# The second prefix tile's norm before the modulation is complete, and later modulation slabs behind the fourth x tile

## The diff under test

The squares, sums, broadcast and products of tile 1 are put ahead of modulation slabs 2 and 3 on TensorE and ahead of the first scaling pass on ScalarE. The norms of tiles 2 and 3 move to a later place in the tiles before them; from tile 4 on the order is as before. On the DMA queues, slabs 4 to 7 (and all that follows on GpSimd's queue) wait until x tile 3 has landed, x tile 2 (and what follows on SyncE's queue, two blocks of 512 KB among it) waits until the value weights have landed, and slabs 4 to 7 are multiplied one tile later than before.

```diff
@@ -142,7 +142,7 @@
         tile_of = lambda k: (k - 1) // 4
         place = {}
         if NPT >= 8:
-            MODS = {0: [4], 1: [5], 2: [6], 3: [7], 5: [8], 6: [9, 10], 7: [11]}
+            MODS = {1: [4], 2: [5], 3: [6], 4: [7], 5: [8], 6: [9, 10], 7: [11]}
         else:
             MODS = {0: [4, 5, 6, 7], NPT - 1: [8, 9, 10, 11]}
 
@@ -497,16 +497,17 @@
 
             e.wait_ge(S("ld_c"), 16 * NCONST)
             e.wait_ge(S("d_sil"), 3)
-            for j in range(2):
-                mod(j)
+            mod(0)
             n1p(0)
-            for j in range(2, 4):
-                mod(j)
+            mod(1)
+            n1p(1)
+            mod(2)
+            mod(3)
 
             for t in range(NPT):
                 if t == 0:
                     e.wait_ge(S("d_wg"), 1)
-                if t + 1 < NPT:
+                if t + 1 < NPT and t >= 3:
                     n1p(t + 1)
                 pz(t)
                 if t > 0:
@@ -517,6 +518,8 @@
                         pgates_c(t)
                         if t == NPT - 1:
                             n1(ni(0), TS)
+                    if b == 0 and t + 1 < NPT and t in (1, 2):
+                        n1p(t + 1)
                     if b == 1:
                         pgates_a(t)
                     if b == 2:
@@ -822,17 +825,19 @@
                 pre_sq(0, b)
             e.wait_ge(S("ld_ck"), 32)
             act(knb[:, :, :, :], knf[:, :].rearrange("p (k d) -> p k d", d=64).unsqueeze(2).to_broadcast([128, 2, 2, 64]), AF.Copy, "a_ckb")
-            pre_rs(0)
-            pre_pass(0, 0, KC)
             for b in range(4):
                 pre_sq(1, b)
+            pre_rs(0)
+            pre_rs(1)
+            pre_pass(0, 0, KC)
 
             for t in range(NPT):
                 nxt, nxt2 = t + 1 < NPT, t + 2 < NPT
-                if nxt:
+                late = t in (1, 2)
+                if nxt and t >= 3:
                     pre_rs(t + 1)
                 pre_g(t)
-                if nxt2:
+                if nxt2 and t >= 3:
                     pre_sq(t + 2, 0)
                     pre_sq(t + 2, 1)
                 if not nxt:
@@ -840,16 +845,22 @@
                     sq1(ni(0), x1v(0), TS)
                 for b in range(4):
                     pre_k(t, b)
+                    if late and nxt and b == 0:
+                        pre_rs(t + 1)
+                    if late and nxt2 and b < 3:
+                        pre_sq(t + 2, b)
                     if b == 1 and not nxt:
                         e.wait_ge(S("ld_xb1"), 16)
                         sq1(ni(1), x1v(1), 128)
                     if b == 3:
                         pre_e(t)
-                    if nxt:
+                    if nxt and not late:
                         pre_pass(t + 1, 2 * b, 2 * b + 2)
+                if late and nxt:
+                    pre_pass(t + 1, 0, KC)
                 if nxt2:
-                    pre_sq(t + 2, 2)
-                    pre_sq(t + 2, 3)
+                    for b in range(0 if t == 0 else 3 if late else 2, 4):
+                        pre_sq(t + 2, b)
 
             rstd1(ni(0), TS)
             rstd1(ni(1), 128)
@@ -1273,7 +1284,10 @@
             for b in range(4):
                 pre_r(0, b)
             for b in range(4):
-                pre_h(0, b)
+                pre_r(1, b)
+            for t in range(2):
+                for b in range(4):
+                    pre_h(t, b)
             e.wait_ge(S("ld_ck"), 32)
             e.wait_ge(S("d_chp"), 1)
             cp(vsw[4][:, :, 0:64], vf[:, :].rearrange("p (k d) -> p k d", d=64), "d_vs")
@@ -1283,29 +1297,43 @@
                 mod_add(j)
             e.wait_ge(S("d_mod"), 4)
             gammas(0, gn1T, 8)
-            for b in range(4):
-                pre_r(1, b)
 
             for t in range(NPT):
                 nxt, nxt2 = t + 1 < NPT, t + 2 < NPT
+                late = t in (1, 2)
                 pre_z(t)
-                if nxt:
+                if nxt and t >= 3:
                     pre_h(t + 1, 0)
                     pre_h(t + 1, 1)
                 if not nxt:
                     r1(ni(0), TS)
+                if nxt and t == 1:
+                    pre_r(2, 2)
+                    pre_r(2, 3)
+                if nxt and t == 2:
+                    pre_r(3, 3)
                 if t > 0:
                     pre_chat(t - 1)
-                if nxt:
+                if nxt and t >= 3:
                     pre_h(t + 1, 2)
                     pre_h(t + 1, 3)
+                if late and nxt:
+                    pre_h(t + 1, 0)
                 pre_nf(t)
-                if nxt2:
+                if nxt2 and t > 0:
                     pre_r(t + 2, 0)
+                if late and nxt:
+                    pre_h(t + 1, 1)
                 pre_m(t)
-                if nxt2:
+                if late and nxt:
+                    pre_h(t + 1, 2)
+                if nxt2 and t >= 3:
                     pre_r(t + 2, 1)
                 pre_g(t)
+                if late and nxt:
+                    pre_h(t + 1, 3)
+                if nxt2 and late:
+                    pre_r(t + 2, 1)
                 if not nxt:
                     e.wait_ge(S("ld_xs"), 16)
                     h1(ni(0), x1v(0), hTk(0), TS)
@@ -1315,12 +1343,17 @@
                 pre_v(t, 1)
                 if not nxt:
                     h1(ni(1), x1v(1), hTk(1), 128)
-                if nxt2:
+                if nxt2 and t > 0:
                     pre_r(t + 2, 2)
                 pre_v(t, 2)
-                if nxt2:
+                if nxt2 and t >= 3:
                     pre_r(t + 2, 3)
                 pre_v(t, 3)
+                if nxt2 and t == 2:
+                    pre_r(t + 2, 3)
+                if nxt2 and t == 0:
+                    pre_r(2, 0)
+                    pre_r(2, 1)
                 for j in MODS.get(t, []):
                     mod_add(j)
 
@@ -1437,6 +1470,7 @@
                 load_wa(j)
             e.dma_start(out=win[:, :, C_K:C_K + 512], in_=wk_d).then_inc(S("ld_wk"), 16)
             e.dma_start(out=win[:, :, C_V:C_V + 512], in_=wv_d).then_inc(S("ld_wv"), 16)
+            e.wait_ge(S("ld_xr1"), 16 * (min(4, NPT) // 2))
             for j in range(4, 8):
                 load_wa(j)
             e.dma_start(out=win[:, :, C_AK:NA], in_=wr_d).then_inc(S("ld_wr"), 16)
@@ -1551,6 +1585,8 @@
                 if t == NPT:
                     break
                 e.wait_ge(S("d_hp"), 4 * (t - 2) + 4)
+                if t == 2:
+                    e.wait_ge(S("ld_wv"), 16)
                 e.dma_start(out=xr[t % 2][:], in_=xp_d[t]).then_inc(S("ld_xr%d" % (t % 2)), 16)
             for t in range(min(2, NMT)):
                 e.wait_ge(S("d_hp"), 4 * (NPT - 2 + t) + 4)
```

## What the kernel has to compute

```python
mod = silu(c) @ w_ada + b_ada            # 6 vectors of 1024: shift1, scale1, gate1, shift2, ...
h   = rmsnorm(x, g_norm1) * (1 + scale1) + shift1
z   = h @ w_in                           # mLSTM q|k|v|o|i|f, window-attention q|k|v
# mLSTM: state C, n, m carried along the sequence; attention over own chunk + 2 previous
x   = x + gate1 * (concat(mlstm, attn) @ w_out)
x   = x + gate2 * (relu(rmsnorm(x)*(1+scale2)+shift2 @ w_up)**2 @ w_down)
```

## Where the time went without the edit

| what | before |
|---|---|
| median time (1859.59 to 1864.88) | 1862.24 us |
| the profiled execution's time / its span | 1860.94 / 1859.3 us |
| TensorE / VectorE / ScalarE busy | 92% / 52% / 44% |
| TensorE busy in 0 to 40 / 40 to 80 / 80 to 120 us | 2.52 / 5.76 / 37.96 us |
| DMA share in the same three stretches | 0.96 / 1.08 / 1.05 |
| granted clock in the same stretches | 1.00 |
| first main step's matmuls begin | 259.70 us |

### One profiled run, no edit

How to read it: one execution, slowest core, us unless ns; L and a number is a source line. 1 busy time by engine, 2 the same in 40 slices (tenths; PEclk the granted TensorE clock), 3 DMA queues, 4 the chain that set the end, 5 groups by cost and what they waited for, 6 DMA issues and landing times.

```text
span 1859.3 us, 38618 instructions; the slowest of 8 cores (1850.6 to 1859.3 us)
## 1 busy us (share of the span) xinstructions
PE 1702.9 (92%) x13649; PEld 981.1 (53%) x13649; DVE 972.1 (52%) x2637; ACT 816.3 (44%) x1532; POOL 97.5 (5%) x180
## 2 busy tenths in 40 slices
PE   0399977887999999999999999999999999999997
PEld 0255545665555555555555555555555555555443
DVE  2377656665555555555555655555556555543210
ACT  2587634544553355335533553355335433442210
POOL 3100011010000000000000000000000000000000
PEclk9999986888999999999999999999999999999999
DMA  9999567697223433343234323422343234224543
GB/s 188 209 216 199 137 110 206 131 208 208 103 103 126 173 103 103 125 171 103 103 125 170 103 103 125 171 103 103 126 170 103 103 125 159 92 92 142 175 157 125
DMA packets 49545, 260.09 MB, mean 140 GB/s; under 512 B 5712, under 2 KB 9712, under 8 KB 25680
## 3 DMA queue, kind: packets, MB, share of 16 engines
q1 hardware_dynamic: 25872, 172.79, 27.4%
q0 software_dynamic: 23488, 84.84, 20.5%
HBM read 260.99 MB, written 34.48 MB: 159 GB/s over the span
## 4 chain that ended last, share of the span: by engine, by line
PE 78%; DVE 6%; ACT 5%; DMA 5%; issue 4%; POOL 0%; DVEq 0%; ACTq 0%; POOLq 0%; SPq 0%
PE psp L461 23%; PE psp L483 22%; PE psp L235 12%; PE psp L317 6%; PE psp L445 6%; DMA sb_h2T<-w_ada 3%; ACT sb_uT L612 2%; DMA wdn_s<-sb_fs 2%; PE psp L413 1%; ACT sb_PmA L612 1%; ACT sb_sq L612 1%; PE psp L435 1%; DVE sb_hT L937 1%; ACT sb_Eo L612 1%; PE psp L425 1%
## 5 line engine op out<-in xcount | busy, mean ns | idle before, releaser
L461 PE MATMUL psp<-sb_h2T,sb_fs 128*128 128x512 bf16 x2048 | 476.9, 380 | 3.6 <-DMA sb_fs<-wup_s 2.9
L483 PE MATMUL psp<-sb_uT,sb_fs 128*128 128x512 bf16 x2048 | 473.8, 379 | 0.6 <-DMA sb_fs<-wdn_s 0.5
L461 PEld LDWEIGHTS psp<-sb_h2T,sb_fs 128*128 128x128 bf16 x2048 | 193.1, 98 | 204.5 <-issue 5.9
L483 PEld LDWEIGHTS psp<-sb_uT,sb_fs 128*128 128x128 bf16 x2048 | 193.2, 98 | 202.2 <-issue 1.5
L612 ACT ACTIVATE sb_uT<-psp 128x512 bf16<-128x512 f32 x288 | 171.9, 597 | 243.6 <-PE psp L461 236.8
L942 DVE SCALAR_TENSOR_TENSOR sb_xr<-psp,sb_modT,sb_xr 128x128 f32<-128x128 f32 (+1 forms) x320 | 120.0, 425 | 272.9 <-PE psp L445 149.6
L235 PE MATMUL psp<-sb_win,sb_hT 128*128 128x512 bf16 (+3 forms) x1056 | 236.2, 370 | 0.6 <-DVE sb_vf L947 0.4
L932 DVE TENSOR_TENSOR sb_uT<-sb_uT 128x512 bf16<-128x512 bf16 x256 | 108.4, 423 | 216.1 <-ACT sb_uT L612 215.8
L235 PEld LDWEIGHTS psp<-sb_win,sb_hT 128*128 128x128 bf16 (+1 forms) x1056 | 105.5, 101 | 107.6 <-issue 12.0
L612 ACT ACTIVATE sb_sq<-sb_xr 128x1024 f32<-128x1024 f32 x48 | 99.1, 2064 | 110.7 <-DVE sb_rs L952 89.3
L317 PE MATMUL psp<-sb_hT,sb_win 128*128 128x128 bf16 (+1 forms) x2112 | 128.6, 220 | 0.6 <-DVE sb_G L932 0.5
(11 more groups left out here) (214 smaller groups left out, 1765.2 us busy)
## 6 DMA issues: line engine op xcount, KB each, us to landing
sb_fs<-wup_s SPq DMA_DIRECT2D x64, 1024.0 KB, 5.1
sb_fs<-wdn_s SPq DMA_DIRECT2D x64, 1024.0 KB, 5.3
sb_xr<-xp SPq DMA_DIRECT2D x8, 2048.0 KB, 14.4
sb_xb<-xmb SPq DMA_DIRECT2D x32, 512.0 KB, 6.1
ym<-sb_xr POOLq DMA_DIRECT2D x64, 256.0 KB, 4.4
sb_xr<-xm POOLq DMA_DIRECT2D x12, 1024.0 KB, 7.0
sb_fs<-w_ada POOLq DMA_DIRECT2D x24, 256.0 KB, 42.9
sb_h2T<-w_ada POOLq DMA_DIRECT2D x24, 256.0 KB, 34.7
```

Source lines behind the costliest of these rows:

```text
L461: i = e.matmul(pb, lhsT=fs[q % 2][:, kc, (s % 4) * 128:(s % 4 + 1) * 128], rhs=h2T[u % 2][:, kc, :], start=(kc == 0), stop=(kc == KC - 1))
L483: i = e.matmul(pb, lhsT=w[:, j, :], rhs=uT[:, j, :], start=(j == 0), stop=(j == 31))
```

## Timing with the edit

The kernel needs nearly the same time, 0.22% less.

The change made the kernel a little faster: 1857.14 us against 1861.59 us (medians of 43 and 42 runs), 4.45 us less; the ratio is 0.9978 with a 95% interval of 0.9970 to 0.9986. The forecast was 1849 us with a range of 1840 to 1860, so the time lies in the range, whose upper end is close to the kernel before; but the gain is a third of the 13 us that were forecast.

The account below looks back on a forecast made before the run. The prediction took loads to bind first and a serial chain second where the change acts. It summed 15.5 us off and 3 back to about 13 us saved: 1849 us, range 1840 to 1860.

Parts of the forecast that it names:

- Tile 1's norm off the path: Before tile 0: tile 1's squares, sums and broadcast move into the slab wait; tile 0 begins at about 69, not 79.4: 10 us.
- Less traffic beside slab 3: Before tile 0: x tile 2 and two blocks (3.1 MB) leave the way; the fourth slab lands 4 to 7 us earlier.
- Waits in tiles 1 and 2: In tiles 1 and 2: tile 2's norm needs x tile 2 late; 2 to 4 us charged, 3 in the sum.
- The way to the other side: After tile 1: slab 4, held until x tile 3 lands, makes TensorE wait some 25 us: about 1874 us in all.

## Review

### Why the prediction was right about the start and wrong about the sum

The main cause of the measured 4.45 us (ratio 0.9978): the holds on the DMA queues (slabs 4 to 7 until x tile 3 has landed, x tile 2 until the value weights have) let slab 3, the last that tile 0's scaling needs, land some 5 us earlier, and the earlier norm of tile 1, worth 10.6 us at tile 0's start, was given back through tiles 1 and 2, 10.0 us by the medians of eight cores. With the holds alone in the old order of work the kernel took 1853.27 us, ratio 0.9972 (0.9960 to 0.9983): as much as the whole change. With the new order alone it took 1867.27 us, ratio 1.0041 (1.0025 to 1.0058). Both were measured on a chip on which the kernel before took 1858.39 us; each ratio is to the kernel before on the same chip.

- **Tile 1's norm off the path, 10 us: right.** From slab 3's matmul to tile 0's gates it was 18.2 us before and 7.6 after, in the new order with holds and without them, and 18.2 with the holds alone.
- **Less traffic beside slab 3, estimated at 4 to 7 us: right in size.** Slab 3 was multiplied at 57.3 us before and 52.5 after, 51.5 with the holds alone. Which of the two holds does it wasn't tried apart; the load that leaves the stretch ahead of slab 3 is x tile 2 with its two blocks. On the profiled core before, SyncE's queue had 77.3% of the DMA engines' time in 52 to 61 us and GpSimd's 23.7%; after the change GpSimd's had 105.4% and SyncE's none. What the prediction missed is that the new order needs the holds: without them SyncE sent x tile 3 at 46.56 us instead of 85.86, as its buffer came free, and x tile 2 at 39.94 instead of 47.61, and slab 3 came at 62.7. That transfers issued by different engines run on the same 16 DMA engines and interleave is what the Trainium skill states in "DMA: Bandwidth & Descriptors", section "Issuing engines are not separate DMA queues". The trace agrees: with SyncE's loads in earlier, slab 3, on GpSimd's queue, came 5.4 us later than before.
- **Waits in tiles 1 and 2, charged at 2 to 4 us (3 in the sum): the step that failed.** From tile 0's gates to the last slab it took 10.0 us more than before (179.1 against 169.1). Tiles 1 and 2 took 27.0 and 28.3 us instead of 21.5 each, and those from tile 3 on were as before. The broadcasts of the sums of tiles 2 to 5 came at 86.8, 110.2, 133.2 and 156.2 us, 23 us apart, and 21.5 to 22.6 us apart before: TensorE had run ahead of the norms, and the norms set the pace. Tile 0 began 15.4 us earlier, but the broadcast for tile 2 came only 8.4 us earlier and that for tile 5 only 4.7. The prediction looked for a late x tile 2, which had landed on seven of the eight cores when ScalarE turned to it (at 76.43 us on the profiled core) and came 0.88 us late on the eighth; what was late were the sums.
- **Tile 1's share is shown.** VectorE's first sum of tile 2 stood behind the last value product of tile 0. TensorE waited 3.44 us for the sums in tile 1, and on six of the eight cores the granted clock was then at the lower level: eight key matmuls took 2.47 to 3.62 us, against 1.89 on the other two. With those two sums moved ahead, tile 1 took 22.0 us, the wait was gone, the mean granted clock in 60 to 100 us was 1.00 instead of 0.91 of full speed on the profiled cores, and the kernel took 1848.56 us, ratio 0.9937 (0.9916 to 0.9958). By the ratio that is 11.7 us off 1861.59, near the 13 that were forecast, and it needed one more edit. The Trainium skill states in "PSUM — Partial Sum Buffer", section "Engine vs sequencer instructions", that VectorE's queue is strictly first in, first out. The trace agrees: the sum started at 81.97 us though its square was done at 78.48.
- **Tile 2's share is shown in part.** X tile 4 came late: its load took 14.07 us and lay on the chain that ended last, and ScalarE waited 0.2 to 5.2 us for it on seven of the eight cores; on the eighth, where it was in time, tile 2 still took 27.7 us. With the two sums moved ahead and slabs 5 to 7 held behind x tile 4 no core waited for it, and tile 2 fell from 28.2 to 26.8 us (ratio 0.9947, no better than without that hold). The 5.3 us above 21.5 that stayed go, as the rows read, with the place of tile 4's broadcast: TensorE waited 3.75 us on every core for tile 4's sums (1.37 us a tile before, on the profiled core), whose fourth square stands behind tile 3's eight scaling passes on ScalarE, and tile 2 holds this second broadcast, 2.0 us, beside tile 3's. Moving one piece moved the wait and did not end it: with tile 4's broadcast later, tile 2 took 24.6 us and tile 3 26.0, ratio 0.9952; with tile 4's first sum later, the broadcast's wait grew to 7.37 us and tile 2 took 28.8, ratio 0.9945. The change lets tiles 2 and 3 be normed later in the tile before them and goes back to the early place for tile 4, and this return reads as a price that is paid once, which is not shown. Whether another order, with ScalarE's squares moved too, is free of it wasn't tried.
- **The way to the other side, a wait of some 25 us for slab 4: not taken.** Slab 4 was held until x tile 3 landed and was still there in time; its matmul, at 107.24 us on the profiled core, waited for nothing on any core.

### What to carry to other kernels

When work is moved ahead of a wait, ask what follows that work in every engine and queue. Here TensorE started 15.4 us earlier, but the norms of the next tiles came only 8.4 to 4.7 us earlier, and with nothing to hold them the freed buffers sent loads into the stretch that was waiting for others. Price a new order by the cadence of the slowest chain behind it, here 21.5 us a tile before and 23 after, and not by the start alone; and look whether an in-order engine meets a product that waits for TensorE ahead of a sum that is ready.

### What was not expected

- The order alone made the kernel slower by 0.41%, though it takes 10.6 us off the start: slab 3 came 5.4 us later with the x loads that it brings forward, TensorE waited up to 5.2 us for the key weights in tile 0, and tiles 1 and 2 took 26.3 and 28.8 us instead of 21.5 each.
- A wait of 3.44 us was followed by the lower of TensorE's two clock levels (1.2 against 2.4 GHz) on six cores and not on the other two, so tile 1 took 25.1 us on those two and 26.4 to 27.8 on the six.
- After the holds the DMA engines are not full: their share in 60 to 100 us is 0.75 on the profiled core (to 0.89 on the others), 1.08 on the profiled core before, and the prefix still ends earlier.
